# A mixture-of-experts transformer step on one core: routing, shared expert and first gathers interleaved between mixers and experts

## The edit

- The transposes and router scores of a tile follow that tile's LayerNorm, between the projections of later tiles. The turned rows go into hT, whose columns of that tile the projection no longer needs, and no longer into xT.
- ScalarE takes Sqrt in place of Ln and Exp, and VectorE takes the reciprocal.
- The shared expert is split into steps (gate and up, turned hidden rows, down), with two sets of buffers and other PSUM banks, and its steps stand between the steps of the routing in each engine's queue.
- The routing finds the two largest of each group of eight with wide reductions in place of 40 MAX8, and marks the six largest with match_replace in place of comparisons and a prefix sum. The prefix sum that remains shifts inside buffers with 32 zeroed columns ahead of them, without a copy for each step. The weights of a token are divided as before.
- The lists of the first two experts and their gathers are made in this block, on banks 2 and 3; the block behind it starts with the third.
- Buffers move with it: the third set of expert weights lies in xT, and only one row buffer is zeroed in the experts' block.

The diff, cut to its core ("..." also where removed lines are left out; they stand in the listing above):

```diff
@@ -2291,15 +2305,29 @@
                 sp.dma_start(x1_rows[t0:t0 + n], x1p[t % 2][0:n]).then_inc(x1_out[t % 2], 16)
             sp.wait_ge(o_banked, NTILE)
             first_weights(2)
-            sp.wait_ge(x1_out[0], 16 * 3)
-            sp.wait_ge(x1_out[1], 16 * 2)
             sp.wait_ge(first_in, 16 * 9)
+        @block.gpsimd
+        def _(pool):
+            for n in range(2):
+                nc.gpsimd.memset(runs[n][:, :, 0:32], 0.0).then_inc(runs_zeroed, 1)
+            pool.wait_ge(x1_out[0], 16 * 3)
+            pool.wait_ge(x1_out[1], 16 * 2)
+            for i in range(AHEAD):
+                pool.wait_ge(list_ready, i + 1)
+                pool.sem_inc(pool_turns, 1)
+                nc.gpsimd.indirect_dma_start(out=xg[i], out_offset=None, in_=x1_rows,
+                                             in_offset=bass.IndirectOffsetOnAxis(ap=rows_i[:, i, 0:1], axis=0),
+                                             bounds_check=NTOK - 1, oob_is_err=False).then_inc(xg_in, 16)
+            pool.wait_ge(xg_in, 16 * AHEAD)
...
         @block.tensor
         def _(pe):
             mm, tr = nc.tensor.matmul, nc.tensor.transpose
-            for t in range(NTILE):
+            def project(t):
                 t0, n = tok(t)
                 if t >= 2:
                     pe.wait_ge(res_ready, 2 * (t - 1))
...
+            def route_scores(t):
                 t0, n = tok(t)
                 pe.wait_ge(x1_ready, t + 1)
...
+                pe.wait_ge(x1t_ready, 2 * t + 2)
+                if t == 0:
+                    pe.wait_ge(r_in, 96)
+                for k in range(KD):
+                    last = mm(banks[6][0:n, t * NE:(t + 1) * NE], hT[:, k, t0:t0 + n], wr[:, k], start=(k == 0), stop=(k == KD - 1))
+                last.then_inc(lg_banked, 1)
+            def gate_up(t):
                 t0, n = tok(t)
+                if t == 0:
+                    pe.wait_ge(sh_in, 48)
+                    pe.wait_ge(res_ready, 2 * NTILE - 2)
+                if t >= 2:
+                    pe.wait_ge(s_h_ready, t - 1)
+                pe.wait_ge(x1t_ready, 2 * t + 2)
                 for k in range(KD):
...
+                    last = mm(banks[2 + t % 2][0:n, :], hT[:, k, t0:t0 + n], shgu[:, k], start=(k == 0), stop=(k == KD - 1))
+                last.then_inc(s_gu_banked, 1)
+            def turn_hidden(t):
+                n = tok(t)[1]
+                pe.wait_ge(s_h_ready, t + 1)
+                pe.wait_ge(x1t_ready, 2 * NTILE)
                 if t >= 1:
...
+                    pe.wait_ge(s_ht_saved, t)
                 for f in range(2):
-                    last = tr(banks[1][:, f * P:f * P + n], shs[1][0:n, f * P:f * P + P], ident[0:n, 0:n])
+                    last = tr(banks[5][:, f * P:f * P + n], shs[t % 2][1][0:n, f * P:f * P + P], ident[0:n, 0:n])
                 last.then_inc(s_ht_banked, 1)
+            def down(t):
+                n = tok(t)[1]
                 pe.wait_ge(s_ht_saved, t + 1)
+                pe.wait_ge(res_ready, 2 * NTILE)
                 if t >= 1:
                     pe.wait_ge(s_y_added, 2 * t)
                 for half in range(2):
                     for f in range(2):
-                        last = mm(banks[2 + half][0:n, :], shs[2][:, f * P:f * P + n], shd[:, f, half * 512:half * 512 + 512],
+                        last = mm(banks[half][0:n, :], shs[t % 2][2][:, f * P:f * P + n], shd[:, f, half * 512:half * 512 + 512],
                                   start=(f == 0), stop=(f == 1))
                 last.then_inc(s_y_banked, 1)
...
+            def count_experts():
+                pe.wait_ge(mask_ready, 1)
+                for u in range(NTILE):
+                    mm(banks[7][:, 320:384], ones[:, :], mask2[:, u, 0], start=(u == 0), stop=(u == NTILE - 1))
+                for u in range(NTILE):
+                    last = mm(banks[7][:, 384:386], mask2[:, u].rearrange("p a e -> p (a e)"), ones[:, 0:2], start=(u == 0), stop=(u == NTILE - 1))
+                last.then_inc(cnt_banked, 1)
+                pe.wait_ge(maskg_ready, 1)
+                for t in range(NTILE):
+                    out = banks[4][:, t * P:t * P + P] if t < 4 else banks[6][:, 384:512]
+                    last = tr(out, maskg[:, t].rearrange("p a e -> p (a e)"), ident[:, :])
+                last.then_inc(maskg_banked, 1)
+            def permute():
+                pe.wait_ge(maskg_saved, 1)
+                pe.wait_ge(perm_ready, 1)
+                for t in range(NTILE):
+                    mm(banks[4][:, t * NE:t * NE + NE], maskgT[0:64, t], perm[0:64], start=True, stop=True)
+                    mm(banks[6][:, t * NE:t * NE + NE], maskgT[64:P, t], perm[64:P], start=True, stop=True)
+                mm(banks[7][0:1, 386:450], routing[0:64, 2 * NE + 1:2 * NE + 2], perm[0:64], start=True, stop=True).then_inc(perm_banked, 1)
+            def positions():
+                mask = rt[1]
+                pe.wait_ge(mask_ready, 2)
+                for t in range(NTILE):
+                    for u in range(t + 1):
+                        mm(banks[7][:, t * NE:(t + 1) * NE], (tri if u == t else ones)[:, :], mask[:, u], start=(u == 0), stop=(u == t))
+                for u in range(NTILE):
+                    last = mm(banks[7][:, 320:384], ones[:, :], mask[:, u], start=(u == 0), stop=(u == 4))
+                last.then_inc(pos_banked, 1)
+            def make_list(i):
+                pe.wait_ge(parts_ready, 1)
+                pe.wait_ge(onehot_ready, i + 1)
+                for t in range(NTILE):
+                    last = mm(banks[2 + i][:, 0:9], onehot[i][:, t], Rb[:, t, :, i], start=(t == 0), stop=(t == NTILE - 1))
+                last.then_inc(list_banked, 1)
+            project(0)
+            project(1)
+            for t in range(3):
+                route_scores(t)
+                project(t + 2)
+            route_scores(3)
+            gate_up(0)
+            route_scores(4)
+            gate_up(1)
+            turn_hidden(0)
+            gate_up(2)
+            down(0)
+            turn_hidden(1)
+            gate_up(3)
+            count_experts()
+            down(1)
+            turn_hidden(2)
+            gate_up(4)
+            permute()
+            down(2)
+            turn_hidden(3)
+            positions()
+            down(3)
+            turn_hidden(4)
+            pe.wait_ge(s_h_ready, NTILE)
+            for i in range(AHEAD):
+                make_list(i)
+            down(4)
...
+            def rows_turned(t):
                 t0, n = tok(t)
                 for half in range(2):
                     i = 2 * t + half
                     sc.wait_ge(x1t_banked, i + 1)
-                    actv(xT[:, 4 * half:4 * half + 4, t0:t0 + n], banks[4 + i % 2][:, :].rearrange("p (k n) -> p k n", k=4)[:, :, 0:n],
+                    actv(hT[:, 4 * half:4 * half + 4, t0:t0 + n], banks[4 + i % 2][:, :].rearrange("p (k n) -> p k n", k=4)[:, :, 0:n],
                          ACT.Copy).then_inc(x1t_ready, 1)
+            def gate(t):
+                n = tok(t)[1]
+                sc.wait_ge(s_gu_banked, t + 1)
+                if t >= 2:
+                    sc.wait_ge(s_h_ready, t - 1)
+                actv(shs[t % 2][0][0:n], banks[2 + t % 2][0:n, 0:DE], ACT.Silu).then_inc(s_sg_ready, 1)
+            def hidden_turned(t):
+                n = tok(t)[1]
+                sc.wait_ge(s_ht_banked, t + 1)
+                if t >= 2:
+                    sc.wait_ge(s_y_banked, t - 1)
+                actv(shs[t % 2][2].rearrange("p (f n) -> p f n", f=2)[:, :, 0:n], banks[5][:, 0:2 * P].rearrange("p (f n) -> p f n", f=2)[:, :, 0:n],
+                     ACT.Copy).then_inc(s_ht_saved, 1)
+            for t in range(NTILE):
+                n = tok(t)[1]
+                if t >= 1:
+                    rows_turned(t - 1)
+                sc.wait_ge(var_ready, t + 1)
+                actv(lnst[0:n, 2:3], lnst[0:n, 1:2], ACT.Sqrt, bias=eps[0:n, 1:2]).then_inc(std_ready, 1)
+                reorder(t)
+            rows_turned(NTILE - 1)
             sc.wait_ge(lg_saved, 1)
             actv(rt[0], rt[0], ACT.Exp, scale=-1.0).then_inc(sc_exp, 1)
...
+            gate(0)
+            gate(1)
+            hidden_turned(0)
+            gate(2)
+            hidden_turned(1)
+            gate(3)
             sc.wait_ge(maskg_banked, 1)
             actv(maskgT[:, 0:4], banks[4].rearrange("p (t n) -> p t n", t=4), ACT.Copy)
-            actv(maskgT[:, 4], banks[5][:, 0:P], ACT.Copy).then_inc(maskg_saved, 1)
+            actv(maskgT[:, 4], banks[6][:, 384:512], ACT.Copy).then_inc(maskg_saved, 1)
+            hidden_turned(2)
+            gate(4)
+            hidden_turned(3)
+            hidden_turned(4)
...
             for t in range(NTILE):
                 n = tok(t)[1]
+                row = x1[0:n, t]
                 dve.wait_ge(o_banked, t + 1)
                 for half in range(2):
                     cs = slice(half * 512, half * 512 + 512)
...
```

(142 more changed lines are left out.)

154 lines of the change are left out of this document (33 added, 121 removed).

## The program it belongs to

```python
xp = _layer_norm(DEEPNORM_ALPHA * xp + hp @ w_out[l], ln1_g[l], ln1_b[l])      # xs the same
xp = _layer_norm(DEEPNORM_ALPHA * xp + _moe_ffn(xp, *moe_w), ln2_g[l], ln2_b[l])

def _moe_ffn(x, w_router, b_router, w_gate, w_up, w_down, ws_gate, ws_up, ws_down):
    scores = jax.nn.sigmoid(jnp.einsum('td,de->te', xt.astype(F32), w_router.astype(F32)))
    sel = scores + b_router.astype(F32)
    grp_score = jnp.sum(lax.top_k(sel.reshape(T, N_GROUPS, N_EXPERTS // N_GROUPS), 2)[0], -1)
    _, top_g = lax.top_k(grp_score, TOPK_GROUPS)
    gmask = jnp.any(top_g[..., None] == jnp.arange(N_GROUPS), axis=1)
    sel = jnp.where(jnp.repeat(gmask, N_EXPERTS // N_GROUPS, axis=1), sel, NEG)
    _, idx = lax.top_k(sel, TOP_K)
    wts = jnp.take_along_axis(scores, idx, axis=1)
    wts = wts / jnp.sum(wts, -1, keepdims=True) * ROUTED_SCALE
    ...
    def expert_block(args):
        tok, e = args
        xb = x_pad[tok]
        hb = jax.nn.silu(xb @ w_gate[e]) * (xb @ w_up[e])
        return hb @ w_down[e]
    ...
    shared = ((jax.nn.silu(xt @ ws_gate) * (xt @ ws_up)) @ ws_down).astype(F32)
    return (routed + shared).astype(x.dtype).reshape(shp)
```

## Where the time went without the edit

| | before |
|---|---|
| median of 3 executions | 2447.74 us (2435.26 to 2452.96) |
| profiled execution | 2439.91 us, span 2438.1 us |
| TensorE (PE) busy in the span | 1989.1 us, 82% |
| VectorE (DVE) busy | 853.9 us, 35% |
| ScalarE (ACT) busy | 705.5 us, 29% |
| GpSimd (POOL) busy | 393.1 us, 16% |
| mean granted TensorE clock | 0.898 |
| moved by DMA | 353.86 MB |

### One profiled run, no edit

One profiled execution on the slowest core, in us unless ns is written; L12 is line 12 of the kernel. 1 busy time (PEld: TensorE's weight loads), 2 busy tenths in 40 slices (PEclk: granted clock), 3 DMA queues, 4 the chain that ended last, 5 costly groups with the idle time before them and its releaser, 6 DMA issues. The chain is left out here.

```text
span 2438.1 us, 27400 instructions
## 1 busy us (share of the span) xinstructions
PE 1989.1 (82%) x10376; PEld 1346.8 (55%) x10376; DVE 853.9 (35%) x1745; ACT 705.5 (29%) x1453; POOL 393.1 (16%) x400
## 2 busy tenths in 40 slices
PE   7599899899898669998799878987498888888840
PEld 4377777777776558755455444442354554545520
DVE  0034534534534320184555432322622222222228
ACT  1122233233133112385476444220011111211211
POOL 0001101101101120061111143000022222322210
PEclk9799999999999579998799989979599999999975
DMA  2520111111100043152000164610079999999964
GB/s 96 165 62 27 51 49 38 44 47 45 36 20 20 1 122 110 32 156 68 18 18 1 47 199 157 247 77 0 10 276 406 389 416 381 403 404 381 383 250 153
DMA packets 152862, 353.86 MB, mean 145 GB/s; under 512 B 21787, under 2 KB 106820, under 8 KB 127298
## 3 DMA queue, kind: packets, MB, share of 16 engines
q1 hardware_dynamic: 130466, 291.83, 32.4%
q0 software_dynamic: 22272, 60.33, 7.3%
HBM read 334.63 MB, written 35.79 MB: 152 GB/s over the span
## 5 line engine op out<-in xcount | busy, mean ns | idle before, releaser
L693 PE MATMUL bank<-xT,arena 128*128 128x272 f32 x1280 | 327.9, 408 | 2.0 <-DMA arena<-in_w_in 1.3
L693 PEld LDWEIGHTS bank<-xT,arena 128*128 128x128 f32 x1280 | 244.9, 198 | 48.9 <-DMA arena<-in_w_in 1.5
L1028 POOL TENSOR_TENSOR arena<-arena 128x512 f32<-128x512 f32 x48 | 52.3, 1090 | 641.0 <-DVE arena L1130 441.3
L2624 POOL DMA_INDIRECT y_rows<-arena,rows_i x64 | 86.1, 1345 | 395.3 <-DVE rows_i L2783 252.6
L2680 PE MATMUL bank<-arena 128*64 128x256 f32 x1056 | 124.1, 388 | 26.3 <-issue 17.3
L1331 PE MATMUL bank<-xT,arena 128*128 128x272 f32 x512 | 120.2, 399 | 12.8 <-DMA arena<-in_w_in 12.8
L1331 PEld LDWEIGHTS bank<-xT,arena 128*128 128x128 f32 x512 | 99.1, 194 | 33.6 <-DMA arena<-in_w_in 12.9
L2680 PEld LDWEIGHTS bank<-arena 128*64 128x64 f32 x1056 | 86.7, 139 | 52.3 <-issue 21.8
L2808 DVE SCALAR_TENSOR_TENSOR arena<-arena,bank 64x256 f32<-64x256 f32 x50 | 33.8, 675 | 205.7 <-ACT arena L2750 205.7
L2677 PE MATMUL bank<-arena 128*128 128x512 f32 x160 | 82.0, 672 | 17.9 <-DMA arena<-in_w_exp_up 15.5
L953 ACT ACTIVATE arena<-bank 128x512 f32<-128x512 f32 x48 | 28.7, 597 | 228.8 <-PE bank L782 209.4
(11 more groups left out here) (537 smaller groups left out, 3608.7 us busy)
## 6 DMA issues: line engine op xcount, KB each, us to landing
arena<-in_w_exp_gate SPq DMA_DIRECT2D x43, 1024.0 KB, 10.8
arena<-in_w_exp_up SPq DMA_DIRECT2D x43, 1024.0 KB, 15.7
arena<-in_w_exp_down SPq DMA_DIRECT2D x43, 1024.0 KB, 11.0
arena<-in_w_in SPq DMA_DIRECT2D x56, 512.0 KB, 3.9
hT<-in_w_exp_gate SPq DMA_DIRECT2D x21, 1024.0 KB, 10.5
hT<-in_w_exp_up SPq DMA_DIRECT2D x21, 1024.0 KB, 17.1
kvt<-in_w_exp_down SPq DMA_DIRECT2D x21, 1024.0 KB, 12.6
arena<-y_rows SPq DMA_DIRECT2D x4, 3072.0 KB, 10.8
```

What stands on the lines that cost most here:

```text
L693: last = mm(banks[2 * (i % 2) + half][:, 0:HALF], wh[blk % RING][:, k, :], xT[:, k, half * HALF:(half + 1) * HALF], start=(k == 0), stop=( ...
L2624: nc.gpsimd.indirect_dma_start(out=y_rows if wide else y_halves, out_offset=bass.IndirectOffsetOnAxis(ap=rows_i[:, i % 6, 1:2], axis=0), i ...
```

## On the chip

Run time went down by 2.7%.

| | before | after |
|---|---|---|
| median | 2444.99 us (2435.26 to 2452.96, 10 executions) | 2377.67 us (2367.62 to 2385.69, 10 executions) |
| ratio to before | | 0.9727, 95% interval 0.9704 to 0.975 |
| profiled span | 2438.1 us | 2368.9 us |
| first projection of the block begins | 1533.55 us | 1529.11 us |
| first expert's gate and up product begins | 1763.05 us | 1694.56 us |

The kernel became 67.3 us faster by the medians. The span shrank by 69.2 us, and it falls into three parts: 64.05 us inside the stretch that the change rewrites, 4.44 us ahead of it, in mixers that the change does not touch, and 0.71 us behind it.

What follows compares the result with a forecast made beforehand. TensorE's 86 to 93 us of work and VectorE's routing chain both give lists at about 1690 to 1704; first expert 50 to 64 us earlier, its product 2 to 3 us shorter; counted 56 us, 2447.7 to 2391 us, range 2376 to 2410.

Steps and rivals of the forecast that it cites:

- The overlap of 65 and 49 us: Between output projection and first expert: shared expert (65 us, VectorE mostly idle) and routing (49 us, TensorE partly idle) would overlap.
- TensorE's work behind the projections: From end of projection at about 1604: transposes, scores, gate and up, down, hidden transposes, routing matmuls; 86 to 93 us.
- VectorE's scores at 1631 to 1637, lists at 1690 to 1704, first product at 1699 to 1713: Timeline before the experts: last scores, lists from both chains, then first expert's matmuls, 50 to 64 us before the old 1763.
- Eight wide or short operations in place of 40 MAX8: In VectorE's routing: 40 MAX8 (8.13 us) become eight operations of about 3 us, and a prefix sum goes.
- Gather and transposes in 9 us: Between the lists and the first expert's matmuls: gather and transposes take some 9 us.
- 2 to 3 us given back by the first expert's product: First expert's product, 9.93 us against 7.04 near full clock, gives back 2 to 3 us as TensorE no longer rests before.
- The experts' stage shifts whole: Behind the first expert's start: the experts' stage keeps its order and should shift whole.
- The strongest way to the other side: In-order queues interlock VectorE and TensorE, experts bound by weight loads take back the rest: about 2440 us; within 1% 0.04.

## Review

### Why the prediction was right in kind and 11 us short

The forecast was 2391 us (2376 to 2410) from 2447.7, a gain of 56 us. Measured were 2377.67 us, 67.3 us under the 2444.99 of before. The range held it by 1.7 us, less than single executions differ (2367.6 to 2385.7), so that it held owes something to luck.

**The main cause, as measured.** Routing (VectorE) and shared expert (TensorE) no longer follow each other. With that alone undone, by putting the shared expert ahead of the routing in every queue, the kernel took 2404.5 us, and the stretch between the block's first projection and the first expert's product grew from 165.5 us to 192.5; before the change it was 229.5. That is 27.0 of 64.05 us, the largest single part. The rest, each undone alone: scores of each tile between the projections, 12.9 us (2391.9 us); cheaper routing arithmetic, 8.3 us (2386.3 us); lists and gathers made ahead, 5.8 us in the trace (2378.4 us, not told apart by the times). These four add up to 54.0, not 64: none of them undoes the double-buffered tiles or the new LayerNorm, and what one part brings hangs on the others. With the shared expert ahead of the routing, its tiles one by one cost 10.8 us more, and the old arithmetic 13.1 us, where beside the shared expert it cost 8.3: in the overlapped order VectorE has waits for TensorE that take up part of its added work.

**The overlap of 65 and 49 us (forecast: both chains in one stretch).** Right. After the change the stretch from the last scores to the lists is 59 us, with TensorE busy for 55.1 and VectorE for 35.5.

**TensorE's work behind the projections (forecast: 86 to 93 us with the last down product).** This was the mis-sized term. The same terms add up to 82 us in the profile after, part of them now between the projections: transposes and scores take 14.0 us where "about 20" was forecast, the routing matmuls with the first two lists 10.0 where 10 to 17 was, gate and up 35.4 as forecast, hidden transposes 1.8, and down 20.9 instead of 18.5, since one product ran slowly. That is 7.5 us under the middle of the forecast, and nearly the 8 us by which the stretch shrank more than the 56 us. The other 3 us lie outside the stretch. The forecast took the scores (15.52 us for 80 matmuls) as the kernel before ran them, behind the rest of 10 us and 6.11 us of transposes. This is their stretch in that kernel, with the columns length, busy PE, PEld, DVE, ACT, POOL, clock, DMA share, GB/s:

```profile
1621.60:1637.10 15.50, 15.43 (x80) 15.16 (x80) 0.00 (x0) 0.01 (x1) 0.00 (x0) 0.51 0.16 68
```

The granted clock was 0.51 there, the lower of the two levels (1.2 GHz), though TensorE was busy for 15.43 of 15.50 us. Between projections, behind 14 us of 128x512 matmuls, the same matmuls run at the upper level (2.4 GHz), 2.00 us for the 16 of a tile. What to draw from it: look at the granted clock beside every duration of TensorE, and read a duration at 0.5 anew if the change puts other work ahead of it. The Trainium skill, "TensorE: Matmul & The Clock Gate", section "HAM oscillation — how this bites in real kernels", tells of a matmul kernel whose groups are parted by waits for DMA and start throttled each time. This trace has the like behind a wait for VectorE: a down product without a rest took 3.60 us at a granted clock of 1.00, one of the same shape behind a rest of 3.06 us took 6.44 at 0.57. Not every rest did this: behind 0.74 us of it the scores still took 2.00 us.

**VectorE's scores at 1631 to 1637, lists at 1690 to 1704, first product at 1699 to 1713.** Counted as in the profile before (the block began 4.44 us earlier in the profile after) they came at 1629, 1688 and 1699.0. The first two are 2 us ahead of the early edge, by the term above; the third is at the edge, since the gather took 2 us longer than forecast.

**Eight wide or short operations in place of 40 MAX8 (forecast: 3 us in place of 8.13).** Right: 3.3 us. The Trainium skill, "Perfetto Trace Analysis", section "Optimizing Scalar/DVE Operations", says that each operation carries its own overhead and that grouping pays where the engine is saturated. The trace agrees on the overhead: a MAX8 over 8 columns took 203 ns, one over 64 columns 256 ns (both in the kernel before), and a reduction of 320 columns 480 ns. On the gain: where the routing stood alone the whole of the cheaper arithmetic gave 13.1 us, beside the shared expert 8.3.

**Gather and transposes in 9 us.** It took 11.1 us (1683.45 to 1694.56), since the block waits for two gathers before it ends. With the lists left to the experts' block, the first transposes follow the first list by 6.0 us instead of 8.6.

**2 to 3 us given back by the first expert's product.** Too much: it took 8.67 us instead of 9.93, a gain of 1.3 us, since TensorE still rests for 5.1 us before its transposes. With extra matmuls that left a rest of 1.4 us there, it took 7.11 us.

**The experts' stage shifts whole.** Right: from the first product to the end it took 675.05 us before and 674.34 after, and 672.2 to 675.0 in all six other kernels.

**The strongest way to the other side, queues that interlock.** The waits are there, 7.05, 2.33, 7.39 and 3.79 us on VectorE up to the lists, all for TensorE. They take up part of what cheaper VectorE work can bring, but with all of them in it the stretch is still 27.0 us shorter than with the shared expert ahead of the routing. Nor did the experts take anything back, as the line above shows.

**The clock as the cause in place of the overlap.** It was tried: with the shared expert ahead of the routing and TensorE kept busy by matmuls that nothing reads, the stretch was 192.1 us against 192.5 without them, and 165.5 in the overlapped order. The extra matmuls did not hold the clock up through the routing (0.58), but the bound is small: in that order VectorE waits for TensorE for 5.4 of its 36.1 us of routing, and the shared expert ahead of it already ran at a granted clock of 1.00. So most of the 27 us come from two engines at work at once.

**What stays open.** The medians fell 3.3 us more than the stretch. In the eight profiles the block's first projection begins anywhere from 1520.4 to 1542.0 us, behind mixers that are the same in all of them. That scatter hides parts of 5 us in the times, and no run here was made to find its source. The stretch itself is from one profile of each kernel, and its first eight matmuls took 5.20 to 6.54 us. Nor was the LayerNorm's Sqrt tried alone; in the trace the wait before the normalising step fell from 1.95 us to 0.43.

### What to carry to other kernels

When one stretch is bound by one engine and the next by another, put their steps side by side in each in-order queue before making either cheaper: here that order gave 27 us, and it took up part of what the cheaper arithmetic would have brought alone (13.1 us fell to 8.3). Fill a wait of TensorE for a LayerNorm with any matmuls that are ready; the rest itself is only part of the price (8.3 of 13.6 us), the slower matmuls behind it are the other. Measure such parts by a stretch between two fixed instructions of the trace when the span around it scatters by more than they are worth. Before forecasting, read the granted clock beside each duration of TensorE: here scores taken at 0.51 made the forecast 6 us too long.

### What the runs showed of the hardware

The granted clock did not follow TensorE's busy time. In the kernel that was kept busy, 14.0 us of 128x512 matmuls at a granted clock of 1.00 were followed by routing matmuls of 2 to 128 columns with rests of 0.21 to 0.93 us ahead of some of them. These are the two stretches, with the columns length, busy PE, PEld, DVE, ACT, POOL, clock, DMA share, GB/s:

```profile
1682.00:1696.60 14.60, 13.72 (x32) 5.68 (x31) 13.62 (x42) 0.00 (x0) 0.00 (x0) 1.00 0.01 2
1696.60:1713.30 16.70, 14.83 (x87) 13.94 (x88) 12.27 (x28) 0.77 (x2) 0.00 (x0) 0.58 0.00 0
```

TensorE was busy for 14.83 of 16.7 us, and the clock was 0.58. The scores of the kernel before are a second case, busy for 15.43 of 15.50 us at 0.51. In the changed kernel the same counts and permutation stand between shared-expert products, and its stretch from 1639.8 to 1663.8 us had a granted clock of 1.00; the counts took 1.22 us there, and 2.39 where the shared expert stood ahead of them and TensorE had rested for 14.86 us. What the chip looks at to grant the clock these runs do not show.
